# Semaphores of a staged kernel: numbers from two ranges in turn, zeroed by one instruction, and one barrier between stages

**Profile.** How to read it: one execution, slowest core, us unless ns; L and a number is a source line. 1 busy time by engine, 2 the same in 40 slices (tenths; PEclk the granted TensorE clock), 3 DMA queues, 4 the chain that set the end, 5 groups by cost and what they waited for, 6 DMA issues and landing times. The chain is left out here.

```text
span 4129.2 us, 33574 instructions
## 1 busy us (share of the span) xinstructions
PE 3157.2 (76%) x10192; PEld 1843.0 (45%) x10192; DVE 2610.3 (63%) x5466; ACT 760.5 (18%) x1798; POOL 1240.3 (30%) x1030
## 2 busy tenths in 40 slices
PE   7687446677758098675697683599999999999895
PEld 4374323234425053242253243555555555555553
DVE  2212735487739552791175598678788887788786
ACT  1101112052211111250021213511111111111111
POOL 0000411323423210320042235534444434444442
PEclk9788778858979598766798886899999999999997
DMA  2233255658961534655397611999999999999996
GB/s 101 77 143 130 89 199 194 232 195 320 370 256 60 188 126 159 233 196 170 114 377 291 240 41 42 207 398 416 407 410 416 416 412 406 412 416 415 398 412 253
DMA packets 328725, 1067.45 MB, mean 259 GB/s; under 512 B 127442, under 2 KB 154722, under 8 KB 242146
## 3 DMA queue, kind: packets, MB, share of 16 engines
q0 software_dynamic: 95728, 687.91, 42.0%
q1 hardware_dynamic: 227426, 368.98, 25.3%
q10 hardware_dynamic: 5392, 8.42, 0.5%
HBM read 1015.95 MB, written 49.27 MB: 258 GB/s over the span
## 5 line engine op out<-in xcount | busy, mean ns | idle before, releaser
L200 POOL DMA_INDIRECT lk_rows<-in_expert_uv,lk_ids x640 | 960.3, 1500 | 2061.9 <-DVE lk_sums L241 1964.4
L210 DVE SCALAR_TENSOR_TENSOR lk_rows<-lk_rows,lk_z_rows 128x1024 f32<-128x1024 f32 x648 | 779.1, 1221 | 219.9 <-DMA lk_rows<-in_expert_uv,lk_ids 204.7
L241 DVE SCALAR_TENSOR_TENSOR lk_sums<-lk_rows,lk_weights,lk_sums 128x1024 f32<-128x1024 f32 x647 | 830.2, 1283 | 39.0 <-DVE lk_sums L241 2.3
L2060 PE MATMUL ps<-ex_a,ex_v 128*128 128x384 f32 x2048 | 678.2, 491 | 46.5 <-DVE accT L2095 32.6
L2047 PE MATMUL ps<-zT_C,ex_u 128*128 128x384 f32 x2048 | 672.7, 490 | 50.1 <-DMA ex_u<-in_expert_uT 33.6
L2060 PEld LDWEIGHTS ps<-ex_a,ex_v 128*128 128x128 f32 x2048 | 390.2, 192 | 330.2 <-DVE accT L2095 48.2
L2047 PEld LDWEIGHTS ps<-zT_C,ex_u 128*128 128x128 f32 x2048 | 391.9, 192 | 325.6 <-DMA ex_u<-in_expert_uT 33.8
L218 ACT ACTIVATE lk_weights<-lk_weights 128x2 f32<-128x2 f32 x324 | 65.9, 203 | 1593.5 <-DVE lk_rows L210 1593.2
L2095 DVE TENSOR_TENSOR accT<-accT,ps 128x384 f32<-128x384 f32 x248 | 126.8, 547 | 83.8 <-PE ps L2060 83.8
L223 ACT ACTIVATE lk_weights<-lk_weights,lk_gates 128x1 f32<-128x1 f32 x640 | 153.5, 287 | 10.5
L518 PE MATMUL ps<-w_ret_C,zT_C 128*128 128x512 f32 (+1 forms) x256 | 113.3, 602 | 19.8 <-PEq L85 19.8
(11 more groups left out here) (579 smaller groups left out, 3892.4 us busy)
## 6 DMA issues: line engine op xcount, KB each, us to landing
ex_u<-in_expert_uT SPq DMA_DIRECT2D x128, 512.0 KB, 15.5
ex_v<-in_expert_v SPq DMA_DIRECT2D x128, 512.0 KB, 12.7
gate_scratch<-ga_stage SPq DMA_DIRECT2D x6, 4096.0 KB, 23.1
ex_gates<-gate_scratch SPq DMA_DIRECT2D x128, 192.0 KB, 9.3
mgA_w<-in_w_merge SPq DMA_DIRECT2D x8, 1792.0 KB, 7.3
mgB_w<-in_w_merge SPq DMA_DIRECT2D x8, 1792.0 KB, 9.4
mgC_w<-in_w_merge SPq DMA_DIRECT2D x8, 1792.0 KB, 11.4
lk_rows<-in_expert_uv,lk_ids POOLq DMA_INDIRECT x640, 10.9
```

Of the source, the lines that this page charges most:

```text
L200: pool.indirect_dma_start(out=self.slot[:, s, :], out_offset=None, in_=self.a["expert_uv"], in_offset=bass.IndirectOffsetOnAxis(ap=index, ...
L210: self.nc.vector.scalar_tensor_tensor(out=u, in0=u, scalar=1.0, in1=self.z[:, t % 2, :], op0=ALU.mult, op1=ALU.mult, accum_out=self.w[:, t ...
L241: self.nc.vector.scalar_tensor_tensor(out=total, in0=v, scalar=w, in1=total, op0=ALU.mult, op1=ALU.add).then_inc(self.added, 1)
L2060: last = nc.tensor.matmul(ps[:, HB + m % FB, 0:DENSE], V[:, s, m * P:(m + 1) * P], A[:, s, :], start=(c == 0), stop=(c == GC - 1))
```

**Timings so far.**

- Time, median of 3 runs: 4133.61 us (4128.78 to 4134.49)
- Profiled execution, its own time: 4131.06 us
- Its span in the trace: 4129.2 us
- Mean granted clock of PE: 0.858
- Busy PE, DVE, POOL, ACT: 76%, 63%, 30%, 18% of the span
- Stages A (7): from 3 to 496 us
- Stages B (7): from 501 to 1380 us
- Stages C (8): from 1384 to 2532 us
- Gate, expert, final stage: from 2536, 2682 and 4097 us

**Computes.**

```python
z = rms_norm(x, g_mix)
rq, rk, rv, aq, ak, av, ga, gb = split(z @ w_in)
r_out = rms_norm(retention(rotate(rq), rotate(rk), rv))   # 4 heads, chunks of 128 tokens, a state per head
a_out = rms_norm(diff_attention(aq, ak, av, lam))          # 4 heads, two softmax maps, causal
m = sigmoid(ga) * (r_out @ w_br_ret) + sigmoid(gb) * (a_out @ w_br_att)
h = x + m @ w_out
z2 = rms_norm(h, g_ffn)
sc = top 16 of each half of (z2 @ w_query) against sub_keys; ids, gate = top 16 of the 256 pairs
f = sum over 8 heads x 16 ids of gelu(u[id] . z2) * gate * v[id]       # 16384 experts, rows of 1024
y = rms_norm(h + f, g_final)
```

**Patch.** The arithmetic, the DMA transfers, the tiles and the order of each engine's work stay as they are. What changes is where semaphores come from and what happens between Blocks:

- A class `Numbers` takes 156 semaphore numbers: 36 that are kept for the whole kernel and two ranges of 60. Stages take their semaphores from the two ranges in turn.
- No semaphore is incremented to `ONE` ahead of a Block. They begin at 0, and each `ONE +` in the waits is gone.
- A range is zeroed as a whole by one clear on POOL (L81 of the changed file), when the stage after the one that used it begins. POOL does this as its first instruction behind the Block's barrier, while the other engines go on into the next stage.
- The barriers behind the increments and behind the clears are gone. The Block's own stays. At the kernel's very end one clear of all 156 numbers and one barrier are added.
- The semaphores of the Lookup, of the retention weights and of the output weights come from the 36 kept numbers (15 + 12 + 6 of them are used) and are zeroed at the end only.

```diff
-ONE = 1
...
-        self.eng.wait_ge(self.sem, ONE + self.base + self.n)
+        self.eng.wait_ge(self.sem, self.base + self.n)
+
+
+class Numbers:
+    KEPT, STAGE = 36, 60
+
+    def __init__(self, nc):
+        self.nc, first = nc, min(nc.free_semaphores)
+        self.all = range(first, first + self.KEPT + 2 * self.STAGE)
...
+        self.kept = iter(self.all[:self.KEPT])
+        self.turns = [self.all[self.KEPT + u * self.STAGE:self.KEPT + (u + 1) * self.STAGE] for u in range(2)]
+        self.stage = 0
+
+    def keep(self, name):
+        return self.nc.alloc_semaphore(name, next(self.kept))
+
+    def next_stage(self):
+        if self.stage:
+            self.nc.gpsimd.sem_clear(self.turns[1 - self.stage % 2])
+        self.stage += 1
+        return iter(self.turns[1 - self.stage % 2])
+
+    def done(self):
+        self.nc.gpsimd.sem_clear(self.all)
+        self.nc.all_engine_barrier()
...
 class Scope(ExitStack):
+    numbers = None
     def __init__(self, nc):
         super().__init__()
-        self.nc, self.sems, self.queued = nc, [], []
+        self.nc, self.mine = nc, self.numbers.next_stage()
 
     def sem(self, name):
-        self.sems.append(self.enter_context(self.nc.semaphore(name)))
-        return self.sems[-1]
-
-    def queue_sem(self, name):
-        self.queued.append(self.enter_context(self.nc.semaphore(name)))
-        return self.queued[-1]
-
-    def zero(self):
-        for s in self.sems + self.queued:
-            self.nc.gpsimd.sem_clear(s)
-        self.nc.all_engine_barrier()
-
-    def start(self):
-        for s in self.sems:
-            self.nc.gpsimd.sem_inc(s, ONE)
-        self.nc.all_engine_barrier()
-        self.callback(self.zero)
+        return self.enter_context(self.nc.semaphore(name, next(self.mine)))
 
     def block(self):
-        self.start()
         return self.enter_context(self.nc.Block())
...
-        look_scope = top.enter_context(Scope(nc))
-        look = Lookup(nc, a, mem, look_scope, h_dram, z_dram, sum_dram, B.norm)
-        look_scope.start()
+        look = Lookup(nc, a, mem, numbers, h_dram, z_dram, sum_dram, B.norm)
...
-            with Scope(nc) as ret:
-                w_ret = mem.place(f"w_ret_{p.name}", [P, KD, WR], p.norm, p.ret)
-                w_ret_in = [ret.queue_sem(f"w_ret_loaded{p.name}{b}") for b in range(WR // BANK)]
-                ret.callback(ret.zero)
-                norm_phase(nc, a, ps, ident, mem, p, lam, w_ret, w_ret_in, lookup)
-                retention_phase(nc, a, ps, ident, mem, p, state, rows_s, w_ret, w_ret_in, lookup)
+            w_ret = mem.place(f"w_ret_{p.name}", [P, KD, WR], p.norm, p.ret)
+            w_ret_in = [numbers.keep(f"w_ret_loaded{p.name}{b}") for b in range(WR // BANK)]
+            norm_phase(nc, a, ps, ident, mem, p, lam, w_ret, w_ret_in, lookup)
+            retention_phase(nc, a, ps, ident, mem, p, state, rows_s, w_ret, w_ret_in, lookup)
...
         final_phase(nc, a, ps, ident, mem, accT, look, h_dram, sum_dram)
+        numbers.done()
```

More of the change, by code:

```diff
@@ L147, with __init__ @@
     SLOTS = 7
-    def __init__(self, nc, a, mem, ctx, h_dram, z_dram, sum_dram, first):
+    def __init__(self, nc, a, mem, numbers, h_dram, z_dram, sum_dram, first):
         self.nc, self.a, self.h_dram, self.z_dram, self.sum_dram = nc, a, h_dram, z_dram, sum_dram
@@ L159, in __init__ @@
         self.slot = keep("rows", [P, self.SLOTS, 2 * D], first)
-        self.landed = [ctx.queue_sem(f"lk_landed{s}") for s in range(self.SLOTS)]
-        self.z_in, self.h_in, self.stored = ([ctx.queue_sem(f"lk_{n}{u}") for u in range(2)] for n in (
+        self.landed = [numbers.keep(f"lk_landed{s}") for s in range(self.SLOTS)]
+        self.z_in, self.h_in, self.stored = ([numbers.keep(f"lk_{n}{u}") for u in range(2)] for n in (
             "z2_rows_loaded", "h_rows_loaded", "sums_stored"))
         self.dotted, self.gelu_done, self.weighed, self.added = (
-            ctx.sem("lk_" + n) for n in ("dotted", "gelu_done", "weighed", "added"))
+            numbers.keep("lk_" + n) for n in ("dotted", "gelu_done", "weighed", "added"))
         self.steps = [(t, k) for t in range(LT) for k in range(PICKS)] + [(LT, k) for k in range(PH)]
@@ L196, in gather @@
         if n >= self.SLOTS:
-            pool.wait_ge(self.added, ONE + n - self.SLOTS + 1)
+            pool.wait_ge(self.added, n - self.SLOTS + 1)
         if t and k == min(self.SLOTS, PH) - 1:
@@ L239, in add @@
         else:
-            dve.wait_ge(self.added, ONE + n)
+            dve.wait_ge(self.added, n)
             self.nc.vector.scalar_tensor_tensor(out=total, in0=v, scalar=w, in1=total, op0=ALU.mult,
@@ L276, in build @@
 def build(nc, a, stop=99):
-    top = ExitStack()
-    with top:
-        mem = Memory(nc)
+    with ExitStack() as top:
+        mem, numbers = Memory(nc), Numbers(nc)
+        Scope.numbers = numbers
         def dram(name, shape, dt=F32):
@@ L772, in turn @@
             def turn(t):
[L773 removed]
+                pe.wait_ge(rotated, t + 1)
                 if t:
[L775 removed]
+                    pe.wait_ge(kept, t)
                 for i in range(2 * AH):
@@ L1331, in _, with __init__ @@
                                     ALU.mult).then_inc(a_norm, 1)
-            dve.wait_ge(a_turned, ONE + 1)
+            dve.wait_ge(a_turned, 1)
             nc.vector.tensor_scalar(aT, ps[:, 4, 0:J].rearrange("p (h b) -> p h b", b=NS),
                                     gain[:, 0:1], 1.0 - LAM_INIT, ALU.mult, ALU.mult).then_inc(a_kept, 1)
-class OutWeights(Scope):
-    def __init__(self, nc, a, mem, half):
-        super().__init__(nc)
+class OutWeights:
+    def __init__(self, a, mem, numbers, half):
         self.a = a
         self.cols = [mem.place(f"w_out{half.name}{b}", [P, KD, BANK], half.res) for b in range(2)]
-        self.loaded = [self.queue_sem(f"w_out_loaded{half.name}{b}") for b in range(2)]
-        self.callback(self.zero)
+        self.loaded = [numbers.keep(f"w_out_loaded{half.name}{b}") for b in range(2)]
     def load(self, sp, b):
@@ L1466, in _ @@
             for u in range(2):
-                sp.wait_ge(z_out[u], ONE + 16 * sum(v == u and rows_wanted(t) for i, v, it, t, lo, rows in tiles))
+                sp.wait_ge(z_out[u], 16 * sum(v == u and rows_wanted(t) for i, v, it, t, lo, rows in tiles))
         @block.gpsimd
@@ L1494, in _ @@
             for u in range(2):
-                act.wait_ge(out[u], ONE + 16 * sum(v == u for i, v, it, t, lo, rows in tiles))
+                act.wait_ge(out[u], 16 * sum(v == u for i, v, it, t, lo, rows in tiles))
         @block.tensor
@@ L1501, in product @@
                 if it:
-                    pe.wait_ge(added[u], ONE + it)
+                    pe.wait_ge(added[u], it)
                 for b in range(2):
@@ L1941, in _ @@
                 if n >= SETS:
-                    dve.wait_ge(done, ONE + n - SETS + 1)
+                    dve.wait_ge(done, n - SETS + 1)
                 onehots(oi[:, s, :, :], iT, col, hot_i)
@@ L1962, in _ @@
                 s, part, local = n % SETS, n // PER, n % PER * GT
-                act.wait_ge(done, ONE + n + 1)
+                act.wait_ge(done, n + 1)
                 if part >= 2 and local == 0:
-                    act.wait_ge(out[part % 2], ONE + 16 * (part // 2))
+                    act.wait_ge(out[part % 2], 16 * (part // 2))
                 nc.scalar.activation(stage[:, part % 2, :, local:local + GT].rearrange("p i t -> p t i"),
@@ L1976, in _ @@
             for u in range(2):
-                sp.wait_ge(out[u], ONE + 16 * DT)
+                sp.wait_ge(out[u], 16 * DT)
 def expert_phase(nc, a, ps, mem, half, g_dram, accT, look):
@@ L2145, in _ @@
                 if t - LT >= 4:
-                    pe.wait_ge(added, ONE + t - LT - 3)
+                    pe.wait_ge(added, t - LT - 3)
                 for k in range(KD):
```

471 lines of the change are left out of this document (235 added, 236 removed).

**Outcome.** New time over old: 0.9772, so faster.

| | before | after |
|---|---|---|
| Median | 4132.36 us (4 runs, 4128.78 to 4134.49) | 4036.99 us (4 runs, 4033.64 to 4042.78) |
| Profiled execution, own time | 4131.06 us | 4036.88 us |
| Span in the trace | 4129.2 us | 4035.1 us |
| Mean granted clock of PE | 0.858 | 0.867 |

The changed kernel takes 0.9772 of the time before, 95% interval 0.9755 to 0.9788, or 95.4 us less. 4039 was predicted, in the range of 4029 to 4058.

The account below looks back on a forecast made before the run. No engine fills the span; the target was dead time at barriers between stages, with all engines standing. Removing 95.0 us and adding 0.5 gives net 94.5 us off the 4133.6 us median: 4039 us, range 4029 to 4058.

Parts of the forecast that it names:

- What is removed (95.0 us): Between stages: POOL's 537 clears, 506 increments and 58 barriers at L85 and L80, dead time with all engines standing; 95.0 us.
- SP's 95.0: SP's 90.4 us of waits at L85 and L80, plus 4.6 us for its own drain and wait steps at 58 barriers.
- the count's 91.7: Removed pieces counted at their pitch: clears 38.2 us, increments 39.6, barriers 13.9; sum 91.7 us.
- What is added (0.5 us): End barrier 0.24 us, range clears at three places where POOL is waited for and a last clear, 0.07 each; 0.5 us.
- (b) loads in flight: Norm to retention A: retention weights load during the stop, but no product waits for them; nothing charged, bound 4.2 us.
- (d) PE's clock: Stages begin at 1.2 GHz either way; a kept 2.4 GHz at retention A and similar places gives at most 6 us, uncharged.
- (c) Gathers: Parts B and C: POOL's drain of 8.8 to 11.2 us stays, only the stop behind it goes; no gather is late.
- Rival A: Range clears on POOL cost as much as their numbers one by one: 24 us come back, 4063 us; chance 0.08.
- three places that the prediction named: Where POOL's first instruction is waited for: retention state memset, gate stage iota, perhaps sample stage memsets; 0.07 us each.
- Rivals B and C: At changes of stage, instructions arrive late without the stop's cover: 4077 us, chance 0.06, or 4249 us, chance 0.03.
- rival B: Each of 25 changes of stage waits 1.5 us for instructions: 37 us come back, 4077 us; chance 0.06.
- Rival D: In B and C, engines meet at the Block's barrier later by what they save behind it: 4134 us; chance 0.01.

Follow-up runs that it names:

- the 50 clears on POOL: Changed kernel with 50 clears of one spare semaphore on POOL at each of the 24 changes of stage, no barrier behind them: 4045.03 us, ratio to before 0.9783.

**Why the prediction was right.**

- **What is removed (95.0 us):** right. The stops of before sum up to 94.8 us and those of after to 1.1; the two additive halves were measured alone, 35 us for the increments (counted 39.6) and 31 for the clears (counted 38.2, less the 62 clears left in). Taking SP's 95.0 over the count's 91.7 was right too: a barrier costs 0.33 us on the path, not the 0.24 counted from clear to release. How near the forecast came, 94.5 us against 95.4, is in part luck: the runs tell the gain only to within 7 us.
- **What is added (0.5 us):** mis-sized, in a term too small to matter. The clear of 60 numbers takes 0.35 us where 0.07 was taken, five times as much, and the last one 0.87. The final barrier with its clear keeps SP waiting for 1.1 us instead of 0.31. With these numbers the additions are 1.1 + 2 x 0.35 = 1.8 us. That moves the forecast by 1.3 us to 4040, still within the runs' spread. Two of the prediction's own signs missed by it: a clear under 0.1 us, and an end 2.4 us behind the start of the last output transfer, which came 3.4 us behind it (4031.7 to 4035.1). PE's first product of retention A shows the 0.35: it follows the release by 1.5 us (17.6 to 19.10), before by 1.1 (24.0 to 25.10). The reason given for 0.07, that the instruction has a range even for one number, was no reason: the two clears of the changed kernel show a cost for each number.
- The Trainium skill (page "Runtime: NRT & Kernel Launch", section "The launch sequence") gives about 1.2 us for the zeroing of the user semaphores ahead of a kernel. The clear of 156 numbers took 0.87 us, so that figure was nearer than the 0.07 taken.
- **Nothing late next, (b) loads in flight:** right. Retention A is the boundary with loads in flight. Here are its first 21 us from PE's first product on, in two windows each, first before, then after. The columns are the window, its length, busy time of PE, PEld, DVE, ACT and POOL, PEclk, DMA share and GB/s:

```profile
25.10:32.10 7.00, 7.00 (x11) 3.12 (x12) 0.00 (x0) 0.00 (x0) 0.00 (x0) 1.00 1.07 368
32.10:46.10 14.00, 14.00 (x34) 6.23 (x33) 4.38 (x7) 0.00 (x0) 0.00 (x0) 1.00 0.07 20
```

```profile
19.10:26.10 7.00, 7.00 (x11) 3.02 (x12) 0.00 (x0) 0.00 (x0) 0.00 (x0) 1.00 1.05 385
26.10:40.10 14.00, 14.00 (x34) 6.21 (x33) 4.15 (x6) 0.00 (x0) 0.00 (x0) 1.00 0.36 116
```

  The same number of products in the same time. The transfer that used to end in the stop now runs beside the second window (116 against 20 GB/s), and no product waits for it.
- **(d) PE's clock:** right to charge nothing. The 6 us kept for the lower end of the range had nothing behind them. At retention A the 1.00 in the windows ahead of 29.8 us (before) and 24.2 us (after) is no measurement: the trace's first record of the clock is at these times. The products tell it instead (here those of 25.2 to 29.5 us before and of 19.2 to 24.0 after; xcount, busy us, mean ns of one, idle us ahead):

```profile
L518 PE MATMUL ps<-w_ret_A,zT_A 128*128 128x512 f32 x5 | 4.6, 1094 | 8.1 <-POOL ret_state L503 8.1
```

```profile
L528 PE MATMUL ps<-w_ret_A,zT_A 128*128 128x512 f32 x6 | 5.4, 1070 | 4.3 <-POOL ret_state L513 4.3
```

  The same products last 592 ns from the first clock record on. So PE began at the slower rate in both kernels, behind 8.12 us without work and behind 4.34. At the 22 stages from attention projection A to the expert stage the granted clock at PE's first product is 0.50 in both traces, and so it is in the final stage before. There alone the changed kernel begins at 1.00, without gain (30.2 us, before 30.0). The mean clock rose from 0.858 to 0.867 because the stops are gone: 85 of the 1174 us at 0.50 in the trace of before lay in them, and the trace after has 1075 in all.
- **(c) Gathers:** right, and the point that carries the most. POOL's drain stays at 9 to 12 us, nothing is in flight behind it, and the whole stop is gain. The experiments without the drain show the other case, in which 12 to 16 us of the stops were cover.
- **Rival A, clear number by number:** its mechanism holds, at 5 ns a number and not at 71, so its 24 us became 1 to 2. Of the three places that the prediction named, the 50 clears on POOL delayed two, retention A and the gate stage.
- **Rivals B and C, lost cover for the instructions:** fell. The step from release to SP's first instruction is 0.11 to 0.13 us at 24 of the 25 stages (17.6 to 17.71, 1179.2 to 1179.27); in the gate stage SP has nothing to do for 24 us. Where ACT, DVE or PE's weight load has nothing to wait for, its first instruction comes 0.12 to 0.17 us behind the release, the same before and after. The late start of SP at routing B, the one sign for rival B (0.44 us behind the release before), is not there after; what caused it is not known. And a stop given back costs its length, within 8 us. The Trainium skill (page "Runtime: NRT & Kernel Launch", section "Instruction fetch mechanics") says that a taken branch to a page not held waits for a fetch. No such wait shows at these changes of stage, but no run shows either whether the targets were held.
- **Rival D:** fell; the engines meet at the Block's barrier when they did, as the stages' sums say.
- **The spread of single stages** goes with the clock. The sample stage took 178.7 to 186.2 us over these kernels, and the time in it at a granted clock of 0.50 was shortest in the first (83 us) and longest in the last (104). Before and after, the whole stage (columns as above):

```profile
1868.80:2051.70 182.90, 123.56 (x347) 48.87 (x347) 23.91 (x70) 4.25 (x8) 4.65 (x3) 0.73 0.44 139
```

```profile
1803.20:1981.90 178.70, 119.23 (x347) 47.00 (x347) 24.30 (x70) 4.25 (x8) 4.65 (x3) 0.77 0.45 142
```

  PE is busy for 4.3 us less with the same 347 products, which is the difference of the stage.
- **Left open:** the exact size of the cover, 12 us by the times and 16 by the traces, and why the clock in a stage differs between executions of different kernels when nothing in the stage was changed.

**What to carry to other kernels.**

Work that one engine does at a barrier, with the others waiting, costs its full length however small each instruction; the view to read is the sequencer's wait at the line of the barrier, and the price of the same work off the barrier is only its delay of what waits for that engine (here 8 us instead of 103). Before leaving out one of several synchronisations in a row, ask which of the others makes the same wait: POOL's drain was worth 0 us with another draining barrier behind it and 55 us without. And a stop may be cover where transfers are in flight when it begins: with gathers in flight ahead of the next stage's first loads 12 to 16 of 90 us came back, with the retention weights in flight at retention A none did, and behind a drain none did either.

**What was not expected of the hardware.**

- A clear of a range of semaphores took 44 ns for one number, 352 for 60 and 872 for 156, about 5 ns for each number, while single clears follow each other at 71 ns. 60 numbers in one clear are 12 times cheaper than 60 clears.
- A draining barrier in which all engines already stand cost 0.33 us of the kernel's time (15.7 us for 48).
- POOL's drain lasts until its indirect DMAs have landed, with POOL idle: to 9.6 us behind the end of the last gather's instruction at L80 in the kernel without the Blocks' drains, and to 9.2 in the kernel before at the same place (1208.0 + 11.21 - 1210.04). It moved to the next barrier that drains and kept its length.
- From SP's first load to PE's first product at routing B it took 4.4 us on empty queues (3.6 in the kernel before), 6.7 when the load began 3.5 us behind the end of the last gather's instruction, and 9.5 when it began ahead of the last gather (267 GB/s in the first case, 421 in the last).
